# Fourteen w_lo subtractions of the attention stage put on GpSimd in place of VectorE

## The diff under test

The units from KA0 up to, and not with, the seventh output unit (U_OUT1 + 6), without the four compression units in between that are used whole, get their w_lo from GpSimd: 14 units, each as two instructions of 128 x 512, in the order of the units, each as soon as its w_hi is there. They stand in GpSimd's order behind lo(1), the x_lo of the norm before this stage. LO_AT goes. The output units U_OUT1 + 6, + 7 and + 8 stay on VectorE; their subtractions now stand at the ends of its steps 19, 21 and 24, where LO_AT had them in the steps 22, 24 and 24. Loads and products of these units wait for the count of GpSimd in place of VectorE's.

```diff
+        PL0, PL1 = U_KA[0], U_OUT1 + 6
...
-        POOLED = (U_IN2 + 20, U_IN2 + 21)
+        POOLED = tuple(u for u in range(PL0, PL1) if u not in WHOLE) + (U_IN2 + 20, U_IN2 + 21)
...
-        LO_AT = {2: (U_KA[0],), 4: (U_KA[1],), 6: (U_KA[2],), 8: (U_KA[3],), 10: (U_VA, U_VA + 1), 12: (U_VA + 2,),
-                 14: (U_VA + 3,), 16: (U_OUT1, U_OUT1 + 1), 18: (U_OUT1 + 2,), 20: (U_OUT1 + 3, U_OUT1 + 4),
-                 22: (U_OUT1 + 5, U_OUT1 + 6), 24: (U_OUT1 + 7, U_OUT1 + 8)}
...
@@ VectorE, for s_ in range(24 + 2)
-                for u in LO_AT.get(s_, ()):
-                    split(u)
                 if s_ % 2 and 3 <= s_ < 19:
                     o_out((s_ - 3) // 2)
...
                 if s_ == 7:
                     hid_silu(1)
+                for i, m, at in OUT_AT:
+                    if at == s_ and m:
+                        split(U_OUT1 + i + RING)
...
@@ GpSimd
             lo(1)
+            for u in range(PL0, PL1):
+                if u in WHOLE:
+                    continue
+                pool.wait_ge(sem("hi_done"), u + 1 - whole(u))
+                for half in range(2):
+                    c = slice((u % RING) * UNIT + half * 512, (u % RING) * UNIT + half * 512 + 512)
+                    last = pool.tensor_tensor(wlo[:, c], raw[:, c], whi[:, c].bitcast(F32), ALU.subtract)
+                last.then_inc(sem("lo_pool"), 1)
             lo(2)
             lo(3)
...
-            for u in POOLED:
+            for u in POOLED[-2:]:
                 pool_split(u)
```

## The program it belongs to

```python
def first_block(x, ...):
    for l in range(DEPTH):
        x = x + 0.5 * swiglu(rmsnorm(x, norm_ffn1[l]), w_ffn1_gate[l], w_ffn1_up[l], w_ffn1_down[l])
        x = x + hybrid_mixer(rmsnorm(x, norm_mix[l]), w_in[l], ...)
        x = x + 0.5 * swiglu(rmsnorm(x, norm_ffn2[l]), w_ffn2_gate[l], w_ffn2_up[l], w_ffn2_down[l])
    return rmsnorm(x, norm_final)

def hybrid_mixer(h, w_in, pos_k, w1_k, w2_k, pos_v, w1_v, w2_v, w_out, rel_bias):
    proj = h @ w_in
    qa, ka, va, qb, kcb, vcb, ksb, vsb, kwb, vwb, gb = jnp.split(proj, PROJ_SPLITS, axis=-1)
    ...
    out_a = moba_attention(heads(qa, MOBA_HEADS), heads(ka, MOBA_HEADS), heads(va, MOBA_HEADS), ...)
    ...
    out_b = nsa_attention(heads(qb, NSA_HEADS), heads(kcb, NSA_KV_GROUPS), ...)
    ...
    return o @ w_out
```

## The kernel as it stood

| | |
|---|---|
| time, median of 3 runs | 904.61 us (904.0 to 904.64) |
| profiled execution | 904.64 us, its span 902.8 us |
| PE (TensorE matmul) busy | 877.6 us, 97% |
| DVE (VectorE) busy | 587.5 us, 65% |
| ACT (ScalarE) busy | 480.7 us, 53% |
| POOL (GpSimd) busy | 96.4 us, 11% |
| L1839, DVE, w_lo<-w_raw,w_hi | 98 instructions, 122.0 us |

### Its profile

How to read it: one execution, slowest core, us unless ns; L and a number is a source line. 1 busy time by engine, 2 the same in 40 slices (tenths; PEclk the granted TensorE clock), 3 DMA queues, 4 the chain that set the end, 5 groups by cost and what they waited for, 6 DMA issues and landing times.

```text
span 902.8 us, 14824 instructions
## 1 busy us (share of the span) xinstructions
PE 877.6 (97%) x5181; PEld 733.4 (81%) x5181; DVE 587.5 (65%) x906; ACT 480.7 (53%) x727; POOL 96.4 (11%) x97
## 2 busy tenths in 40 slices
PE   6999999999998999999999999999999999999996
PEld 5788888878766778888888878778888999999975
DVE  5655555566678876655555567899776667667665
ACT  6544444447474756544444466666746445445464
POOL 6120000001000001000000022662011000000020
PEclk9999999999999999999999999999999999999998
DMA  9796666554642374655565537453256655655511
GB/s 313 228 265 200 203 212 197 167 154 163 208 162 75 117 210 140 210 191 183 184 197 187 181 111 239 136 164 106 79 167 200 208 186 171 201 186 176 189 55 46
DMA packets 122026, 157.23 MB, mean 174 GB/s; under 512 B 10047, under 2 KB 83011, under 8 KB 121984
## 3 DMA queue, kind: packets, MB, share of 16 engines
q1 hardware_dynamic: 119648, 151.65, 52.8%
q0 software_dynamic: 1888, 4.42, 2.0%
q10 hardware_dynamic: 448, 0.59, 0.2%
HBM read 155.56 MB, written 1.07 MB: 173 GB/s over the span
## 4 chain that ended last, share of the span: by engine, by line
PE 89%; DVE 5%; ACT 3%; DMA 2%; issue 1%; SPq 0%; DVEq 0%; ACTq 0%
PE bank L505 23%; PE bank L507 22%; PE bank L506 22%; PE bank L538 4%; PE bank L537 4%; PE bank L536 4%; DVE w_lo L1839 1%; PE bank L619 1%; PE bank L774 1%; PE bank L986 1%; DMA w_raw<-in_w_in 1%; PE bank L962 1%; DMA w_raw<-in_w_ffn_up 1%; ACT w_hi L1286 1%; PE bank L974 1%
## 5 line engine op out<-in xcount | busy, mean ns | idle before, releaser
L1846 DVE TENSOR_TENSOR w_lo<-w_raw,w_hi 128x1024 fp32r<-128x1024 f32 x180 | 220.2, 1224 | 176.0 <-ACT w_hi L1295 176.0
L1295 ACT ACTIVATE w_hi<-w_raw 128x1024 fp32r<-128x1024 f32 x180 | 190.3, 1058 | 207.0 <-PE bank L507 172.4
L505 PE MATMUL bank<-w_hi,x_hi 128*128 128x512 f32 (+1 forms) x688 | 276.4, 402 | 6.6 <-DVE w_lo L1839 4.4
L507 PE MATMUL bank<-w_hi,x_lo 128*128 128x512 f32 (+1 forms) x688 | 268.0, 389 | 0.0
L506 PE MATMUL bank<-w_lo,x_hi 128*128 128x512 f32 (+1 forms) x688 | 267.6, 389 | 0.0
L505 PEld LDWEIGHTS bank<-w_hi,x_hi 128*128 128x128 f32 x688 | 129.9, 189 | 37.6 <-issue 10.9
L507 PEld LDWEIGHTS bank<-w_hi,x_lo 128*128 128x128 f32 x688 | 129.7, 189 | 27.6
L1839 DVE TENSOR_TENSOR w_lo<-w_raw,w_hi 128x1024 fp32r<-128x1024 f32 x98 | 122.0, 1265 | 42.6 <-ACT w_hi L1286 42.4
L506 PEld LDWEIGHTS bank<-w_lo,x_hi 128*128 128x128 f32 x688 | 130.0, 189 | 23.7
L1286 ACT ACTIVATE w_hi<-w_raw 128x1024 fp32r<-128x1024 f32 x100 | 103.7, 1055 | 47.7 <-PE bank L507 38.1
L505 PE MATMUL bank<-w_hi,h_hi 128*128 128x512 f32 x272 | 107.5, 395 | 1.2 <-DVE h_lo L1956 0.5
(11 more groups left out here) (299 smaller groups left out, 814.5 us busy)
## 6 DMA issues: line engine op xcount, KB each, us to landing
w_raw<-in_w_ffn_gate SPq DMA_DIRECT2D x132, 256.0 KB, 2.9
w_raw<-in_w_ffn_up SPq DMA_DIRECT2D x132, 256.0 KB, 3.1
w_raw<-in_w_ffn_down SPq DMA_DIRECT2D x132, 256.0 KB, 3.0
w_raw<-in_w_in SPq DMA_DIRECT2D x104, 256.0 KB, 3.1
w_raw<-in_w_out SPq DMA_DIRECT2D x32, 256.0 KB, 3.4
w_raw<-in_w_ple_gate SPq DMA_DIRECT2D x16, 256.0 KB, 3.4
arena<-bias_rows POOLq DMA_DIRECT2D x8, 256.0 KB, 4.2
w_raw<-in_cmp_w_k SPq DMA_DIRECT2D x8, 256.0 KB, 3.3
```

The costliest lines, as they stand in the source:

```text
L505: pe.matmul(out_, hi, wh, start=start, stop=False)
L507: return pe.matmul(out_, lo, wh, start=False, stop=stop)
L1295: act.activation(whi[:, slot * UNIT:(slot + 1) * UNIT], raw[:, slot * UNIT:(slot + 1) * UNIT], ACT.Copy).then_inc(sem("hi_done"), 1)
L1846: dve.tensor_tensor(wlo[:, s_], raw[:, s_], whi[:, s_].bitcast(F32), ALU.subtract).then_inc(sem("lo_done"), 1)
```

## Expected

The prediction took TensorE, working in order with hardly any idle time, to bound the attention loop. From 904.61 us it took 2.34 for two waits and added a few tenths for what returns: 902.4 us, between 901.5 and 904.1.

## Measured

New time over old: 1.0082, so slower.

The changed kernel takes 911.56 us (median of 4 runs, 910.94 to 913.11) against 904.43 us before (4 runs). The ratio is 1.0082, with a 95% interval of 1.0064 to 1.0100. The prediction was 902.4 us, between 901.5 and 904.1.

A forecast was written before the change was run, and what follows sets the result against it.

The forecast's parts named there:

- TensorE's two waits for VectorE's w_lo: Attention loop, 230 to 335 us: waits of 0.66 us before 276.30 and 1.68 us at 283.90 go, 2.34 us together.
- what returns: Behind the second w_lo wait, the next product needs ScalarE's copies made at 283.20; a few tenths of a us return.
- the double time of a subtraction on GpSimd: Attention stage: 2.6 us a unit against VectorE's 1.2, hidden because each w_hi is ready many microseconds before the unit's use.
- this relief lies off the path: Attention loop: VectorE's other relief from 14 subtractions, 1.2 us each, gains nothing; TensorE has hardly any idle time left.
- the gain stays: After the w_lo waits: what follows is bound by TensorE, so the 2.34 us, less a few tenths, is kept.
- The slower way: Attention stage: GpSimd and VectorE slow each other in SBUF, half a microsecond in some eight head pairs; 907 us, chance 0.09.
- the two moved subtractions on VectorE: Part of the slower way: two remaining splits, right behind ScalarE's w_hi in VectorE's order, hold up the score reductions.
- GpSimd's cost: Attention stage: two halves of about 1.3 us, judged by an x_lo of the same size; 2.6 us a unit, some 36.

## Looking back

### Why the prediction was wrong

- **That TensorE's two waits for VectorE's w_lo, 2.3 us together, would go: right.** With GpSimd's 28 instructions cut from 512 columns to 8, and all else as in the changed kernel, the time was 902.11 us against 904.29 (ratio 0.9976, 0.9967 to 0.9986), and the stretch that holds both waits, from the scores of the fifth pair of heads to those of the seventh, fell from 17.53 to 15.39 us. In the changed kernel no wait for VectorE's w_lo is left in the stage. The sum, 904.61 less 2.34 and a few tenths more for what returns, also has these terms right: 2.2 us were gained.

- **That the double time of a subtraction on GpSimd is hidden: right for the units themselves, wrong as a reason for no cost.** TensorE waited for GpSimd's w_lo only once, 0.3 us of weight load. But the forecast looked at when GpSimd's result is needed, not at what its 36 us of work do to VectorE meanwhile.

- **That VectorE is only relieved, that this relief lies off the path, and that so the gain stays: this step failed, and it is the main cause.** The sum put at nothing what GpSimd's new work does to VectorE's other instructions; it cost 9.5 us. While a GpSimd subtraction from SBUF to SBUF runs, VectorE's scaling of the probabilities, also from SBUF to SBUF, waits. Its mean rose from 347 to 531 ns (128 x 128) and from 407 to 711 ns (128 x 256), 7.8 us over 32 instructions. TensorE's products of line 972 wait for the scaling, 4.4 us in all, and others for 2.6 us on VectorE's instructions that come behind it. With 28 GpSimd subtractions of the same size, whose result nobody reads, added to the kernel before, and VectorE's subtractions left where they were, the kernel took 917.28 us, 13.0 us more, with scalings of 563 and 711 ns. With GpSimd's subtractions in the changed kernel cut to 8 columns it took 902.11 us, 9.5 us less than with all 512 (911.56), with scalings of 347 and 407 ns. So the change is a gain of 2.2 us and a loss of 9.5. The Trainium skill, SBUF — State Buffer, "Who interferes with whom", says that `tensor_scalar` in a 2-port mode, and an instruction with two SBUF inputs, contend with GpSimd for a shared pair of ports, that the hold lasts for a whole instruction, and that the other side waits in full. The traces agree in the scalings (up to 1397 ns, with a GpSimd instruction of 1.26 us beside them), in VectorE's w_lo with the work added (1218 to 1448 ns), and in what is spared: score reductions from PSUM at 417 ns against 419, reciprocals at 155 ns against 156. That the scaling runs in such a mode no run shows directly; 128 more columns cost it 60 ns (347 to 407) and a score reduction 134 (285 to 419).

- **The slower way was named, but with the wrong size and a chance of 0.09.** It said that the two engines slow each other, half a microsecond in each of eight pairs of heads, for 907 us. By these terms the sum is 906.3 (904.6 and 4.0, less 2.3), so 907 was rounded up, and 911.56 was measured. The loss isn't spread like that. Of the 9.5 us, 6.3 lie in one step, between the scores of the fourth and the fifth pair (13.15 us against 6.83). There GpSimd has three units in a row, 265.43 to 273.01 us, and meets two pairs of scalings. TensorE idles 3.5 us where it had 0.3, and then runs at half of the granted clock (0.50, the 1.2 GHz level) until about 276 us, which is the other 3.1 us. With those three units back on VectorE the step took 7.77 us, the granted clock stayed at 1.00 and the kernel took 908.30 us. The slower way also had the two moved subtractions on VectorE hold up the score reductions. That did not matter: they stand where the change put them in the kernel of 902.11 us as well.

- **What could have been read before.** The trace of the kernel before had the price. At 573 to 580 us, where two of GpSimd's subtractions of 128 x 1024 and a VectorE product with both inputs in SBUF run together, the rows are these:

```profile
573.25 6.96 POOL L2761 TENSOR_TENSOR w_lo<-w_raw,w_hi 128x1024 fp32r<-128x1024 f32 x2 [0.35 <-ACT w_hi L1286]
...
574.51 3.43 DVE L2436 TENSOR_TENSOR arena<-arena 128x1024 f32<-128x1024 f32 x1
```

  There GpSimd's subtractions of 1024 columns take 3.62 and 3.21 us, where two of 512 take 2.5 alone, and VectorE needs 3.43 us for a size that takes it 1.22 alone in the w_lo subtraction. The longest w_lo on VectorE, 2203 ns at 13.75 us against a median of 1224, said the same; a GpSimd x_lo of 128 x 512 ran beside it and took 2.02 us. The prediction took GpSimd's cost from an x_lo that ran beside VectorE work with an operand in PSUM, which is the kind that is spared.

What is not settled: with eight instructions of 128 x 128 in place of two of 128 x 512, the kernel took 912.62 us, and one scaling took 3.18 us, through about seven of them and to the end of GpSimd's queue, while others waited for less than one. So the wait depends on more than the length of the instruction that VectorE meets. The cost of the clock's fall was read from the trace as what is left of the step after the idle time, and not isolated in a run.

### What to carry to other kernels

Here idle time on GpSimd was not free for VectorE. Before moving an elementwise operation there, list VectorE's instructions in the same stretch that work from SBUF to SBUF (`tensor_scalar`, and any with two SBUF inputs), and ask which of them has a consumer without slack. Here a subtraction of 1.22 us that was hardly on the path was exchanged for 2.5 us of holding up a scaling that TensorE waits for. A run that keeps all orders and waits and cuts the moved instructions to a few columns tells quickly whether the plan or its side effect sets the time.

### What was not expected of the hardware

- GpSimd's 128 x 512 subtractions kept their pace (1262 to 1287 ns, minimum and median) while VectorE's scalings, 0.35 and 0.41 us alone, took up to 1.4 us: in the changed kernel nearly all of the loss falls on VectorE. It is not always so. With three units back on VectorE, two of GpSimd's took 4.35 us in place of 2.5 beside a w_lo of VectorE that took 2.31 us.
- Even tiny instructions wait until GpSimd's ends: a `tensor_scalar` of 128 x 16 on VectorE, 0.17 us before, took 1.00 us, and a `tensor_tensor` of 128 x 16 took 0.91 us in place of 0.18, as these rows of the changed kernel show, with GpSimd busy from 261.79 to 264.31:

```profile
262.11 1.00 DVE L2225 TENSOR_SCALAR small<-small 128x16 f32<-128x16 f32 x1
263.14 0.25 DVE L2227 RECIPROCAL small<-small 128x16 f32<-128x16 f32 x1
263.43 0.91 DVE L2230 TENSOR_TENSOR small<-small 128x16 f32<-128x16 f32 x1
...
261.79 2.52 POOL L2749 TENSOR_TENSOR w_lo<-w_raw,w_hi 128x512 fp32r<-128x512 f32 x2
```

- After TensorE had waited 0.63 and 1.95 us, up to 269.48 us, the granted clock was 0.50 for about 6 us, so that 3.2 us more of idle time made the step 6.3 us longer. In the run with three units back on VectorE, a wait of 2.30 us up to 285.93 us left it at 1.00.
